# RG-LRU gate products as half-height tiles, and attention scores of two key sets in one product

## The chip, the cores and the metric

The kernel runs on one NeuronCore of one Trainium2 chip. The metric is the device time of one execution in microseconds, the median of three runs. All data are float32. PE is the matrix engine, ACT, DVE and POOL are the scalar, vector and general engines, SP issues the DMAs.

## The reference, cut to what matters

Two layers of a hybrid decoder over 256 tokens, 1024 wide. A layer has a mixer (sparse attention, an RG-LRU branch, an SSD branch, all fed by one input projection) and a large expert stage. Two things are touched by the change.

```python
# RG-LRU: 16 heads of 64 channels, two gates, each with a 64x64 matrix of its own
xh = xc.reshape(B, S, LRU_HEADS, LRU_BLOCK)
r = jax.nn.sigmoid(jnp.einsum('bshi,hij->bshj', xh, w_r).reshape(B, S, LRU_WIDTH) + b_r)
i = jax.nn.sigmoid(jnp.einsum('bshi,hij->bshj', xh, w_i).reshape(B, S, LRU_WIDTH) + b_i)
# attention: scores of the same query against the keys of two branches (selected, window)
s_s = jnp.einsum('bqghd,bgqnld->bghqnl', qb, kg) * SCALE
s_w = jnp.einsum('bqghd,bkgd->bghqk', qb, kw) * SCALE
```

With 256 tokens all four blocks of 64 keys are selected, and the window of 512 covers everything, so both branches see all keys under the causal mask, each with keys of its own.

## The kernel before, in words

One program writes out, for each engine, the order of its instructions by hand; semaphores join the engines. Nothing is planned at run time: an engine that waits holds up all that stands behind it on that engine.

**Dense products.** Weights come in pieces of 128x2048 over a ring of four. ACT rounds each piece to a high part (`split_hi`, L353), DVE takes the rest (`split_lo`, L361), and PE makes three products per 128-deep step (L370 to L372), 48 per piece ("a unit", 5.7 us of PE). ACT empties the unit's PSUM bank (`take`, L968) and right behind it makes the next piece's high part (`next_hi`).

**Attention stage (about 120 to 285 us in layer 0, 1214.7 us later in layer 1).** There are 16 attention units n: t = 0 or 1 (128 queries each), i = 0 to 7 (a head of each of the two groups). For each n:
- PE `scores(n)` (L732 to L744) multiplies the query head of both groups g with both key sets b. Group g has its 64 channels in partitions 64g to 64g+63, so a product uses half of PE's rows; the result goes to bank 2+g. With t = 0 there are 128 keys, with t = 1 there are 256.
- DVE `row_max(n)` (L1492, L1496), ACT `exps(n)` (L1066, four of them), DVE `coefficients(n)` (L1502, L1503), POOL's product (L1210).
- PE `turn(n)` (L757, transposes), ACT `take_turned(n)` (L1074; for i = 0 also L1077), for t = 1 also DVE (L1513), PE `attend(n)` (L780, L784), which waits for these copies.

In round n of the loop at L817 PE does turn(n-1), scores(n+1), a unit as filler, then attend(n-1); ACT in the same round (L1116) does take_turned(n-1), exps(n+1), the filler's copy and the next high part.

**The LRU gates** are woven into this. `lru_gates(pair)` (L788 to L799) makes tiles f = 2 pair and 2 pair + 1 of 128 channels (two heads each). For a tile there are two products, one per gate, each with a 128x128 weight that holds the two heads' 64x64 matrices on its diagonal and zeros elsewhere, side by side in one bank: bank 5 for even f, bank 0 or 1 of the fillers for odd f. Pairs 0 and 1 stand after scores(0) and scores(1); pairs 2 and 3 stand behind the fillers of rounds 4 and 5, right before attend(3) and attend(4). ACT's `lru_sigmoid(pair)` (L1083 to L1092) empties them with four sigmoids of 128x256, after exps(0), exps(1) and behind the fillers' high parts of rounds 4 and 5. The even tile is free for the next pair by `s_lgev`, the odd one by `s_evac`, the counter by which the fillers' banks come free too (`room`). Behind two pairs each, DVE goes on with `lru_log` (L1526), ACT with `lru_exp` (L1096 to L1098), DVE with `lru_mult` (L1533, L1534), ACT with `lru_root` (L1102), DVE with the scan.

**Small weights.** `smw` holds biases, the gate weights `w_lru` and others; two DMAs per layer bring it, for layer 1 in the middle of layer 0's expert stage.

In the trace a float32 product leaves two records (of a pass each), so "x8" at L797 or L741 is four products. "64*128" in a row of PE is the part of the array, rows by columns, that the instruction uses.

Of the kernel before, what the change touches and what calls it, by code (L numbers as in the profile page):

```python
# [23 lines left out]
ACT = mybir.ActivationFunctionType  # L24
# [6 lines left out]
P = 128  # L31
D = 1024
S = 256
L = 2
NT = S // P
KT = D // P
DH = 64
G = 2
# [31 lines left out]
HALF_LRU = 4  # L70
# [6 lines left out]

_vec = {}
_at = 0
for _name, _n in (("conv_w", 32), ("conv_b", 8), ("b_r", 8), ("b_i", 8), ("lam", 8),  # L80
                  ("xconv_w", 48), ("xconv_b", 12), ("ssm_g", 8), ("pe", 32)):
    _vec[_name] = (_at, _at + _n)
    _at += _n
VEC = _at
LRU_W = 2 * KT * P
W2 = 2 * 2 * DH
SMALL = VEC + LRU_W + W2

# [100 lines left out]
def trunk(nc, x_in, pos_tok, pos_row, const, wstream, small, rows, mix_row, ffn_row, subkeys, xstream, out):  # L189
    V, A, PE, PO = nc.vector, nc.scalar, nc.tensor, nc.gpsimd  # L190
    with ExitStack() as ctx:
# [7 lines left out]
        bank = [banks[:, 512 * i:512 * (i + 1)] for i in range(8)]  # L199
# [29 lines left out]
        s_proj, s_evac = sem("unit_multiplied"), sem("unit_taken")  # L229
# [56 lines left out]
        def layer_programs(layer):  # L286
# [6 lines left out]
            def past(s):  # L293

                return layer * PER_LAYER[s.name]
# [113 lines left out]
            with mix:  # L409
# [9 lines left out]
                smw = sb("smw", [P, SMALL], F32, mix)  # L419
# [36 lines left out]
                def vec(name):  # L456
                    return smw[:, _vec[name][0]:_vec[name][1]]

                w_lru = smw[:, VEC:VEC + LRU_W].rearrange("p (j f c) -> p j f c", j=2, f=KT)
                w2 = smw[:, VEC + LRU_W:SMALL].rearrange("p (j k c) -> p j k c", j=2, k=2)  # L460


                mid = ExitStack()
                with mid:
# [79 lines left out]
                    def lru_bank(f):  # L544
                        return bank_of(lru_place(f)) if f % 2 else bank[5]
# [41 lines left out]
                    def mixer_tensor(pe):  # L587
# [144 lines left out]
                        def scores(n):  # L732
                            t, i = units[n]
                            nk = (t + 1) * P
                            if i == 0:
                                pe.wait_ge(s_cmask, past(s_cmask) + 2 * t + 2)
                            elif n:
                                pe.wait_ge(s_sctk, past(s_sctk) + 2 * n)
                            for b in range(2):
                                for g in range(G):  # L740
                                    mm = PE.matmul(bank[2 + g][:, b * nk:(b + 1) * nk],  # L741
                                                   qT[g * DH:(g + 1) * DH, i, t * P:(t + 1) * P],
                                                   kT[g * DH:(g + 1) * DH, b, 0:nk], start=True, stop=True)
                            mm.then_inc(s_sc, 1)  # L744

                        def turn(n):
# [41 lines left out]
                        def lru_gates(pair):  # L788

                            pe.wait_ge(s_conv, past(s_conv) + pair // 2 + 1)  # L790
                            for f in (2 * pair, 2 * pair + 1):
                                if f % 2:
                                    room(lru_place(f))
                                elif pair:
                                    pe.wait_ge(s_lgev, past(s_lgev) + pair)
                                for j in range(2):
                                    mm = PE.matmul(lru_bank(f)[:, j * S:(j + 1) * S], w_lru[:, j, f, :], xcT[:, f, :],  # L797
                                                   start=True, stop=True)
                                mm.then_inc(s_lg, 1)  # L799

                        def xs_turned(n):

# [133 lines left out]
                    def mixer_scalar(act):  # L936
# [146 lines left out]
                        def lru_sigmoid(pair):  # L1083

                            if pair == 2:
                                act.wait_ge(s_lruh, past(s_lruh) + 1)
                            for f in (2 * pair, 2 * pair + 1):
                                j, o = f % HALF_LRU, lru_bank(f)
                                act.wait_ge(s_lg, past(s_lg) + f + 1)
                                A.activation(gate_r[:, j, :], o[:, 0:S], ACT.Sigmoid, bias=vec("b_r")[:, f:f + 1])  # L1090
                                A.activation(gate_i[:, j, :], o[:, S:2 * S], ACT.Sigmoid, bias=vec("b_i")[:, f:f + 1]
                                             ).then_inc(s_evac if f % 2 else s_lgev, 1)  # L1092

                        def lru_exp(half):
                            act.wait_ge(s_la, past(s_la) + half + 1)
# [1292 lines left out]
def _vectors(v):  # L2388

    return v.reshape(-1, P).T  # L2390


def _layout(a):
# [10 lines left out]
    for l in range(L):  # L2404
# [27 lines left out]
        for g in range(4):  # L2432
# [1 line left out]

        parts = {
            "conv_w": _vectors(a["lru_conv_w"][l]),
            "conv_b": _vectors(a["lru_conv_b"][l]), "b_r": _vectors(a["lru_b_r"][l]),
            "b_i": _vectors(a["lru_b_i"][l]), "lam": _vectors(a["lru_lambda"][l]),
            "xconv_w": _vectors(a["ssm_conv_w"][l]), "xconv_b": _vectors(a["ssm_conv_b"][l]),
            "ssm_g": _vectors(a["ssm_norm_g"][l]),  # L2440
            "pe": np.concatenate([_vectors(a["cmp_pe_k"][l]), _vectors(a["cmp_pe_v"][l])], 1),
        }
        for name, v in parts.items():
            small[l, :, _vec[name][0]:_vec[name][1]] = v
        wl = np.zeros((P, 2, KT, P), np.float32)
        for j, name in enumerate(("lru_w_r", "lru_w_i")):
            for h in range(16):
                o = (h % 2) * 64
                wl[o:o + 64, j, h // 2, o:o + 64] = a[name][l, h]
        small[l, :, VEC:VEC + LRU_W] = wl.reshape(P, -1)  # L2450
        small[l, :, VEC + LRU_W:] = np.concatenate([_tiles(a["cmp_k_w2"][l]), _tiles(a["cmp_v_w2"][l])], 1)
        rows[l] = np.concatenate([a["ssm_dt_bias"][l], a["ssm_a_log"][l], a["ssm_d"][l], a["q_norm_g"][l], a["k_norm_g"][l]])
# [26 lines left out]
```

## Time and profile before

| | |
|---|---|
| median of 3 runs | 2446.38 us (2446.32 to 2447.46) |
| the profiled execution's own time | 2446.36 us |
| its span | 2444.6 us |
| PE busy | 2407.7 us, 98% |
| DVE busy | 1754.2 us, 72% |
| ACT busy | 1398.8 us, 57% |
| POOL busy | 771.6 us, 32% |
| L797 (LRU gate products), all records | x64, median 379 ns each |
| L741 (scores), all records | x256, median 374 ns each |
| L1090 and L1091 (gate sigmoids) | x16 and x16, 474 and 476 ns |

The profile is one execution. "Busy" of PE includes the tail of each product, which runs beside the next one, so the time that a product really takes from PE is read from the distance between starts, or from the chain of work. Shares over the whole span say little of a stage that takes 7% of it; the stage's own rows are further down.

### The profile page before, as it was taken

Reading aid. Unit: us, or ns where it says so; the run is one execution under the profiler, and the core shown is the slowest. Engines: PE = TensorE matmul, PEld = TensorE weight load, DVE = VectorE, ACT = ScalarE, POOL = GpSimd, SP = SyncE. Lnnn points to the kernel's source line nnn. Section 1 sums busy time; section 2 is a strip of 40 time slices with the busy share of each in tenths; the row PEclk is TensorE's granted clock in tenths of the full one; section 3 lists DMA queues with packets and bytes.
Section 4 is the critical chain, followed back from the end, with each engine's and each line's share of the span. In section 5 each row is a group of like instructions: output and inputs, shape, how many; then the busy total and the mean of one; then the engine's idle time right before and its main releaser. Section 6 shows DMA issues by size and latency. Waiting matters only on the chain.

```text
span 2444.6 us, 43423 instructions
## 1 busy us (share of the span) xinstructions
PE 2407.7 (98%) x17494; PEld 2231.9 (91%) x17494; DVE 1754.2 (72%) x2954; ACT 1398.8 (57%) x2062; POOL 771.6 (32%) x436
## 2 busy tenths in 40 slices
PE   8999999999999999999999999999999999999999
PEld 8899899999999988888798999999999999888887
DVE  6978776499389965555678886764994899655555
ACT  5587664444577754445555965644446777544444
POOL 0011300188898820000000122002888988100000
PEclk9999999999999999999999999999999999999999
DMA  6533235355544455566545333453555444555555
GB/s 248 213 132 122 104 138 199 120 183 183 179 159 161 158 185 192 194 216 232 181 182 204 121 133 104 142 184 133 187 183 175 163 156 164 183 196 191 196 191 172
DMA packets 95957, 419.24 MB, mean 171 GB/s; under 512 B 10768, under 2 KB 11152, under 8 KB 78864
## 3 DMA queue, kind: packets, MB, share of 16 engines
q1 hardware_dynamic: 95760, 416.47, 49.6%
q8 instruction: 141, 2.31, 0.4%
q14 instruction: 56, 0.46, 0.1%
HBM read 415.38 MB, written 1.05 MB: 170 GB/s over the span
## 4 chain that ended last, share of the span: by engine, by line
PE 90%; DVE 4%; DMA 3%; ACT 2%; POOL 1%; issue 0%; SPq 0%; DVEq 0%; ACTq 0%
PE banks L2073 27%; PE banks L370 18%; PE banks L371 18%; PE banks L372 18%; PE banks L2055 2%; DMA xr<-in_xstream 1%; DMA ring<-in_wstream 1%; DVE ring_lo L361 1%; PE banks L780 1%; PE banks L741 1%; PE banks L757 1%; PE banks L1914 1%; POOL xr_lo L1772 1%; PE banks L797 1%; PE banks L879 1%; PE banks L892 1%
## 5 line engine op out<-in xcount | busy, mean ns | idle before, releaser
L1767 ACT ACTIVATE xr_hi<-xr 128x1024 fp32r<-128x1024 f32 x512 | 541.1, 1057 | 538.2 <-DMA xr<-in_xstream 537.8
L1772 POOL TENSOR_TENSOR xr_lo<-xr,xr_hi 128x1024 fp32r<-128x1024 f32 x256 | 620.8, 2430 | 399.1 <-ACT xr_hi L1767 398.5
L370 PE MATMUL banks<-featH,xr_hi 128*128 128x256 f32 x2048 | 575.8, 281 | 0.9 <-POOL xr_lo L1772 0.8
L371 PE MATMUL banks<-featL,xr_hi 128*128 128x256 f32 x2048 | 576.0, 281 | 0.0
L372 PE MATMUL banks<-featH,xr_lo 128*128 128x256 f32 x2048 | 575.4, 281 | 0.0
L1772 DVE TENSOR_TENSOR xr_lo<-xr,xr_hi 128x1024 fp32r<-128x1024 f32 x256 | 313.6, 1225 | 301.1 <-ACT xr_hi L1767 300.7
L370 PEld LDWEIGHTS banks<-featH,xr_hi 128*128 128x128 f32 x2048 | 385.7, 188 | 1.8 <-issue 1.3
L372 PEld LDWEIGHTS banks<-featH,xr_lo 128*128 128x128 f32 x2048 | 386.0, 188 | 0.0
L371 PEld LDWEIGHTS banks<-featL,xr_hi 128*128 128x128 f32 x2048 | 385.7, 188 | 0.0
L370 PE MATMUL banks<-featH,ring_hi 128*128 128x256 f32 x1232 | 353.2, 287 | 5.7 <-DVE ring_lo L361 4.5
L371 PE MATMUL banks<-featL,ring_hi 128*128 128x256 f32 x1232 | 347.4, 282 | 0.0
L372 PE MATMUL banks<-featH,ring_lo 128*128 128x256 f32 x1232 | 347.1, 282 | 0.0
L361 DVE TENSOR_TENSOR ring_lo<-ring,ring_hi 128x2048 fp32r<-128x2048 f32 x120 | 274.1, 2287 | 67.9 <-ACT ring_hi L353 65.6
L2073 PE MATMUL banks<-xr_hi,p_hi 128*128 128x512 f32 x1024 | 316.0, 390 | 2.6 <-DVE acts_lo L2305 1.6
L1210 POOL TENSOR_TENSOR tok_z<-tok_z,rst 128x512 f32<-128x512 f32 (+1 forms) x32 | 50.9, 1591 | 843.2 <-DVE rst L1503 843.2
L2073 PE MATMUL banks<-xr_lo,p_hi 128*128 128x512 f32 x1024 | 315.4, 389 | 0.0
L2073 PE MATMUL banks<-xr_hi,acts_lo 128*128 128x512 f32 x1024 | 315.2, 389 | 0.0
L353 ACT ACTIVATE ring_hi<-ring 128x2048 fp32r<-128x2048 f32 x120 | 229.2, 1910 | 106.1 <-PE banks L372 72.2
L370 PEld LDWEIGHTS banks<-featH,ring_hi 128*128 128x128 f32 x1232 | 233.7, 190 | 14.5 <-issue 9.5
L371 PEld LDWEIGHTS banks<-featL,ring_hi 128*128 128x128 f32 x1232 | 233.6, 190 | 0.1
L372 PEld LDWEIGHTS banks<-featH,ring_lo 128*128 128x128 f32 x1232 | 233.4, 189 | 0.0
L2073 PEld LDWEIGHTS banks<-xr_hi,p_hi 128*128 128x128 f32 x1024 | 191.5, 188 | 44.6 <-DVE acts_lo L2305 3.3
(354 smaller groups left out, 4101.2 us busy)
## 6 DMA issues: line engine op xcount, KB each, us to landing
xr<-in_xstream SPq DMA_DIRECT2D x512, 512.0 KB, 3.3
ring<-in_wstream SPq DMA_DIRECT2D x128, 1024.0 KB, 4.8
smw<-in_small SPq DMA_DIRECT2D x4, 617.0 KB, 9.8
first<-in_wstream SPq DMA_DIRECT2D x4, 512.0 KB, 7.8
first<-in_wstream SPq DMA_DIRECT2D x2, 1024.0 KB, 8.2
subk<-in_subkeys SPq DMA_DIRECT2D x2, 1024.0 KB, 7.1
x<-in_x SPq DMA_DIRECT2D x2, 512.0 KB, 6.4
big<-in_mix_row SPq DMA_DIRECT2D x2, 512.0 KB, 5.5
```

Source lines behind the costliest of these rows:

```text
L353: A.activation(hi, w, ACT.Copy).then_inc(s_hi, 1)
L361: V.tensor_tensor(lo, w, hi.bitcast(F32), ALU.subtract).then_inc(s_lo, 1)
L370: PE.matmul(o, s_hi_lo[0], m_hi_lo[0], start=first, stop=False)
L371: PE.matmul(o, s_hi_lo[0], m_hi_lo[1], start=False, stop=False)
L372: return PE.matmul(o, s_hi_lo[1], m_hi_lo[0], start=False, stop=last)
L741: mm = PE.matmul(bank[2 + g][:, b * nk:(b + 1) * nk], qT[g * DH:(g + 1) * DH, i, t * P:(t + 1) * P], kT[g * DH:(g + 1) * DH, b, 0:nk], sta ...
L757: tr = PE.transpose(bank[4 + k][:, j * P:(j + 1) * P], sc[:, n % 2, j, k * P:(k + 1) * P], ident)
L1210: PO.tensor_tensor(sc[:, n % 2, :, 0:nk], sc[:, n % 2, :, 0:nk], over(rst[:, n % 2, 2, :], nk), ALU.mult).then_inc(s_scaled, 1)
L1767: A.activation(xr_hi[:, m % XR], xr[:, m % XR], ACT.Copy).then_inc(s_xhi, 1)
L1772: (PO if m < NKEY else V).tensor_tensor(xr_lo[:, m % XR], xr[:, m % XR], xr_hi[:, m % XR].bitcast(F32), ALU.subtract).then_inc(s_xlo_pool ...
L2055: mm = PE.matmul(gate_bank(g)[:, 2 * j * P:2 * (j + 1) * P], hots(g)[:, j, 0, :], hots(g)[:, j, 1:3, :], start=True, stop=True)
L2073: mm = PE.matmul(bank[2 * t + h][:], p, w[:, m % XR, h * 512:(h + 1) * 512], start=first_one and i == 0, stop=last and i == NKEY - 1)
```

## The change

Two edits and their data.

1. `scores(n)`: for each group one product over both key sets (2 x 128 or 2 x 256 columns) takes the place of two.
2. `lru_gates(pair)`: the weight of a tile is now, for head h, its 64 rows by 128 columns: first the 64 columns of gate r, then those of gate i. Head h of tile f is one product on half of PE's rows, h = 0 and h = 1 in turn. Head h of both tiles of the pair goes to one bank (h = 1 to bank 5, h = 0 to the fillers' bank). Both waits for banks now stand in front of all four products, and the pair is announced once, by 2. In the result, gate r stands in partitions 0 to 63 and gate i in 64 to 127, so `lru_sigmoid` has eight sigmoids of 64x256 for a pair, four for h = 1 (then `s_lgev`) and four for h = 0 (then `s_evac`), after one wait for the pair.
3. The gate weights take 1024 columns of `smw` in place of 2048, and both biases come as one table of 16 columns.

```diff
--- before.py
+++ after.py
@@ -77,12 +77,12 @@
 
 _vec = {}
 _at = 0
-for _name, _n in (("conv_w", 32), ("conv_b", 8), ("b_r", 8), ("b_i", 8), ("lam", 8),
+for _name, _n in (("conv_w", 32), ("conv_b", 8), ("b_gate", 16), ("lam", 8),
                   ("xconv_w", 48), ("xconv_b", 12), ("ssm_g", 8), ("pe", 32)):
     _vec[_name] = (_at, _at + _n)
     _at += _n
 VEC = _at
-LRU_W = 2 * KT * P
+LRU_W = KT * P
 W2 = 2 * 2 * DH
 SMALL = VEC + LRU_W + W2
 
@@ -456,7 +456,7 @@
                 def vec(name):
                     return smw[:, _vec[name][0]:_vec[name][1]]
 
-                w_lru = smw[:, VEC:VEC + LRU_W].rearrange("p (j f c) -> p j f c", j=2, f=KT)
+                w_lru = smw[:, VEC:VEC + LRU_W].rearrange("p (f c) -> p f c", f=KT)
                 w2 = smw[:, VEC + LRU_W:SMALL].rearrange("p (j k c) -> p j k c", j=2, k=2)
 
 
@@ -736,11 +736,9 @@
                                 pe.wait_ge(s_cmask, past(s_cmask) + 2 * t + 2)
                             elif n:
                                 pe.wait_ge(s_sctk, past(s_sctk) + 2 * n)
-                            for b in range(2):
-                                for g in range(G):
-                                    mm = PE.matmul(bank[2 + g][:, b * nk:(b + 1) * nk],
-                                                   qT[g * DH:(g + 1) * DH, i, t * P:(t + 1) * P],
-                                                   kT[g * DH:(g + 1) * DH, b, 0:nk], start=True, stop=True)
+                            for g in range(G):
+                                mm = PE.matmul(bank[2 + g][:, 0:2 * nk], qT[g * DH:(g + 1) * DH, i, t * P:(t + 1) * P],
+                                               kT[g * DH:(g + 1) * DH, :, 0:nk], start=True, stop=True)
                             mm.then_inc(s_sc, 1)
 
                         def turn(n):
@@ -793,10 +791,12 @@
                                     room(lru_place(f))
                                 elif pair:
                                     pe.wait_ge(s_lgev, past(s_lgev) + pair)
-                                for j in range(2):
-                                    mm = PE.matmul(lru_bank(f)[:, j * S:(j + 1) * S], w_lru[:, j, f, :], xcT[:, f, :],
+                            for f in (2 * pair, 2 * pair + 1):
+                                for h in range(2):
+                                    mm = PE.matmul(lru_bank(2 * pair + 1 - h)[:, f % 2 * S:(f % 2 + 1) * S],
+                                                   w_lru[h * DH:(h + 1) * DH, f, :], xcT[h * DH:(h + 1) * DH, f, :],
                                                    start=True, stop=True)
-                                mm.then_inc(s_lg, 1)
+                            mm.then_inc(s_lg, 2)
 
                         def xs_turned(n):
 
@@ -1084,12 +1084,14 @@
 
                             if pair == 2:
                                 act.wait_ge(s_lruh, past(s_lruh) + 1)
-                            for f in (2 * pair, 2 * pair + 1):
-                                j, o = f % HALF_LRU, lru_bank(f)
-                                act.wait_ge(s_lg, past(s_lg) + f + 1)
-                                A.activation(gate_r[:, j, :], o[:, 0:S], ACT.Sigmoid, bias=vec("b_r")[:, f:f + 1])
-                                A.activation(gate_i[:, j, :], o[:, S:2 * S], ACT.Sigmoid, bias=vec("b_i")[:, f:f + 1]
-                                             ).then_inc(s_evac if f % 2 else s_lgev, 1)
+                            act.wait_ge(s_lg, past(s_lg) + 2 * pair + 2)
+                            for h in (1, 0):
+                                for f in (2 * pair, 2 * pair + 1):
+                                    o, b = lru_bank(2 * pair + 1 - h)[:, f % 2 * S:(f % 2 + 1) * S], vec("b_gate")[:, 8 * h + f:8 * h + f + 1]
+                                    for rows_of, dst in ((slice(0, DH), gate_r), (slice(DH, P), gate_i)):
+                                        taken = A.activation(dst[h * DH:(h + 1) * DH, f % HALF_LRU, :], o[rows_of], ACT.Sigmoid,
+                                                             bias=b[rows_of])
+                                taken.then_inc(s_lgev if h else s_evac, 1)
 
                         def lru_exp(half):
                             act.wait_ge(s_la, past(s_la) + half + 1)
@@ -2434,19 +2436,20 @@
 
         parts = {
             "conv_w": _vectors(a["lru_conv_w"][l]),
-            "conv_b": _vectors(a["lru_conv_b"][l]), "b_r": _vectors(a["lru_b_r"][l]),
-            "b_i": _vectors(a["lru_b_i"][l]), "lam": _vectors(a["lru_lambda"][l]),
+            "conv_b": _vectors(a["lru_conv_b"][l]),
+            "b_gate": np.concatenate([a[n][l].reshape(KT, 2, DH).transpose(2, 1, 0).reshape(DH, 2 * KT)
+                                      for n in ("lru_b_r", "lru_b_i")]), "lam": _vectors(a["lru_lambda"][l]),
             "xconv_w": _vectors(a["ssm_conv_w"][l]), "xconv_b": _vectors(a["ssm_conv_b"][l]),
             "ssm_g": _vectors(a["ssm_norm_g"][l]),
             "pe": np.concatenate([_vectors(a["cmp_pe_k"][l]), _vectors(a["cmp_pe_v"][l])], 1),
         }
         for name, v in parts.items():
             small[l, :, _vec[name][0]:_vec[name][1]] = v
-        wl = np.zeros((P, 2, KT, P), np.float32)
+        wl = np.zeros((P, KT, P), np.float32)
         for j, name in enumerate(("lru_w_r", "lru_w_i")):
             for h in range(16):
                 o = (h % 2) * 64
-                wl[o:o + 64, j, h // 2, o:o + 64] = a[name][l, h]
+                wl[o:o + 64, h // 2, 64 * j:64 * (j + 1)] = a[name][l, h]
         small[l, :, VEC:VEC + LRU_W] = wl.reshape(P, -1)
         small[l, :, VEC + LRU_W:] = np.concatenate([_tiles(a["cmp_k_w2"][l]), _tiles(a["cmp_v_w2"][l])], 1)
         rows[l] = np.concatenate([a["ssm_dt_bias"][l], a["ssm_a_log"][l], a["ssm_d"][l], a["q_norm_g"][l], a["k_norm_g"][l]])
```

## Rows read from the trace of the kernel before

**Rows 1.** The page, parts 1 and 4.

```profile
PE 2407.7 (98%) x17494; PEld 2231.9 (91%) x17494; DVE 1754.2 (72%) x2954; ACT 1398.8 (57%) x2062; POOL 771.6 (32%) x436
...
PE 90%; DVE 4%; DMA 3%; ACT 2%; POOL 1%; issue 0%; SPq 0%; DVEq 0%; ACTq 0%
```

**Rows 2.** Windows: us; PE, PEld, DVE, ACT, POOL busy (x); PEclk; DMA share; GB/s.

```profile
139.00:168.00 29.00, 28.98 (x264) 27.01 (x263) 26.32 (x48) 26.49 (x56) 4.17 (x4) 1.00 0.34 120
```

**Rows 3.** The chain of work: start us, us, what.

```profile
138.81 0.64 PE banks L741 x8
...
169.16 1.73 PE banks L797 x8
...
208.33 1.06 PE banks L741 x8
```

**Rows 4.** PE's timeline: start us, us, engine, line, what [idle before <-releaser].

```profile
127.06 0.27 PE L372 MATMUL banks<-featH,ring_lo 128*128 128x256 f32 x1
127.27 0.38 PE L741 MATMUL banks<-kT,qT 64*128 64x128 f32 x2
...
145.25 0.33 PE L780 MATMUL banks<-lxT,tok_kv 128*64 128x128 f32 x2
...
153.26 0.33 PE L780 MATMUL banks<-lxT,tok_kv 128*64 128x128 f32 x2
...
195.46 0.33 PE L780 MATMUL banks<-lxT,tok_kv 128*64 128x128 f32 x2
```

**Rows 5.** ACT's timeline, the sigmoids of pair 0 and the copy behind them.

```profile
132.62 0.48 ACT L1090 ACTIVATE big<-banks,smw 128x256 f32<-128x256 f32 x1
...
133.71 0.48 ACT L1091 ACTIVATE big<-banks,smw 128x256 f32<-128x256 f32 x1
135.62 0.60 ACT L968 ACTIVATE xbcT<-banks 128x512 f32<-128x512 f32 x1 [1.43 <-PE banks L372]
```

**Rows 6.** ACT's timeline, copies that PE waits for and idle times of ACT.

```profile
144.22 0.41 ACT L1077 ACTIVATE lxT<-banks 120x256 f32<-120x256 f32 x1
...
152.63 0.58 ACT L1074 ACTIVATE lxT<-banks 128x512 f32<-128x512 f32 x1
...
168.22 0.40 ACT L1066 ACTIVATE tok_z<-tok_z,rst 128x128 f32<-128x128 f32 x1 [2.60 <-DVE rst L1496]
...
178.85 0.60 ACT L968 ACTIVATE big<-banks 128x512 f32<-128x512 f32 x1 [0.37 <-PE banks L372]
...
188.49 0.60 ACT L968 ACTIVATE big<-banks 128x512 f32<-128x512 f32 x1 [0.91 <-PE banks L372]
...
193.63 0.59 ACT L1074 ACTIVATE lxT<-banks 128x512 f32<-128x512 f32 x1
```

**Rows 7.** Groups of instructions by form, ACT, 40 to 290 us.

```profile
L1026 ACT ACTIVATE xbcC<-banks 64x128 f32<-64x128 f32 x8 | 2.2, 270 | 0.1
...
L995 ACT ACTIVATE tok_kv<-banks 128x128 f32<-128x128 f32 x1 | 0.3, 277 | 2.0 <-PE banks L664 2.0
```

**Rows 8.** DVE's timeline.

```profile
153.41 1.22 DVE L1533 SCALAR_TENSOR_TENSOR big<-xbcC,big 128x1024 f32<-128x1024 f32 x1
...
186.22 0.87 DVE L1526 SCALAR_TENSOR_TENSOR big<-big,sp_x,reset_log 128x256 f32<-128x256 f32 x2
...
203.45 0.69 DVE L1519 COPY tok_q<-banks 128x512 f32<-128x512 f32 x1 [3.49 <-PE banks L784]
```

**Rows 9.** POOL's timeline.

```profile
191.21 3.02 POOL L1210 TENSOR_TENSOR tok_z<-tok_z,rst 128x512 f32<-128x512 f32 x1 [10.37 <-DVE rst L1503]
```

**Rows 10.** Windows again, with the granted clock (PEclk).

```profile
414.80:421.60 6.80, 4.84 (x42) 4.63 (x41) 4.18 (x4) 5.05 (x10) 0.00 (x0) 1.00 0.87 318
421.60:428.40 6.80, 4.97 (x22) 4.58 (x23) 5.17 (x7) 3.22 (x4) 0.00 (x0) 0.50 0.31 131
...
93.90:100.70 6.80, 5.36 (x48) 3.74 (x45) 5.02 (x9) 6.04 (x6) 0.00 (x0) 1.00 0.89 312
```

**Rows 11.** PE's timeline, the end of its longest gap.

```profile
422.87 1.97 PE L1882 MATMUL banks<-cst,h_tok 128*128 128x128 f32 x8 [3.23 <-DVE h_tok L1851]
```

## The prediction

> **What bounds the kernel now.** The page comes first: PE is busy 98% of the span and holds 90% of the chain that ended last [rows 1]. So the first guess is that PE time taken away is time won. The windows of the edited stretch correct it: between 139 and 168 us PE is full, but so is ACT, 26.49 of 29.00 us [rows 2]. The chain, PE's timeline, ACT's timeline and DVE's are therefore read side by side over 126 to 203 us. The reader should see there who waits for whom: ACT's copy `take_turned(1)` (L1074) starts at 152.63, lasts 0.58, and PE's `attend(1)` (L780) starts at 153.26, 0.05 after it [rows 4, 6]. ACT already sets PE's pace at that point. The second layer repeats all of it 1214.7 us later.
>
> **PE, gate products.** Now a pair of tiles costs 8 records (each fp32 product is two) one after the other, 1.73 us or 0.216 each [rows 3]. The changed products have the shape of the t=1 scores, 64*128 with 256 columns. Those take 1.06 for 8 records [rows 3]: two halves of the array run together, 4 rounds of 0.216, and 0.2 is left over. That 0.2 is the change of tile shape: the last full-height product starts at 127.06 and the first half-height one at 127.27, 0.21 where 0.12 is the rhythm, and its own load, 0.1, is in front of it [rows 4]. So a pair falls from 1.73 to 4 x 0.216 = 0.86, a saving of 0.87. Pairs 0 and 1 stand behind scores of the same half height, so their switch only moves to the other side. Pairs 2 and 3 stand between a full-height unit and L780 and get one switch more: 0.67 each. Per layer PE needs 2 x 0.87 + 2 x 0.67 = 3.1 us less.
>
> **PE, scores.** With 128 columns 8 records take 0.64 [rows 3], four rounds of 0.11 and the 0.2 of the switch; afterwards 4 records make two rounds of 0.216: 0.63. With 256 columns 4 x 0.216 becomes 2 x 0.43, the same 1.06. The products halve, the streamed columns do not. I take 0.01 for each of 32 `scores`, under 0.3 us in all, and by bounds nothing to 0.02 each.
>
> **ACT, sigmoids.** The two gates of a head now come out in different partitions, so each 128-partition sigmoid becomes two of 64. Four follow each other at (133.71 - 132.62) / 3 = 0.363 us [rows 5]. Half the partitions cost the same: 64x128 took 270 ns and 128x128 277 ns [rows 7]. A pair costs ACT 4 x 0.363 = 1.45 us more, 5.8 per layer. Bounds: 0.35 to 0.38 each.
> The Trainium skill, "TensorEngine Tiling (Array Packing)", Performance Considerations (PSUM Bottleneck), says that tiling speeds TensorE up but not the emptying of PSUM, which may become the bottleneck; its Overview promises up to 2x for a contraction of 64. By the table alone this change gives 2 x 3.1 = 6.2 us; by the other rule ACT decides, and the rows of ACT have to be walked.
>
> **Loads.** `smw` shrinks by 1024 columns, 0.52 MB per layer, in the same number of DMAs; no wait in the profile names it, so I take nothing (bound: 3 us once, 0.52 MB at the 171 GB/s of the page, if something waited for it).
>
> **The walk through one layer.** Shifts against before, + is later.
> 1. Pair 0: its sigmoids start at 132.62 as before (ACT was busy until then) and end 1.45 later. ACT then idled 1.43 for PE [rows 5]; that idle time takes it all. ACT's next copy comes at 135.53, -0.09. PE at -0.87.
> 2. Pair 1 on PE writes the bank that pair 0's last sigmoid leaves at 132.62 + 7 x 0.363 + 0.48 = 135.64. PE, back early, waits 0.5 for it. PE now -1.2.
> 3. Pair 1's sigmoids have no idle time behind them: ACT is +1.37 (1.45 - 0.09). The copies before `attend(0)` (the last, L1077, 144.22 and 0.41 long [rows 6]) end at 146.0. PE arrives at 145.25 - 1.17 = 144.08 [rows 4] and waits 1.9 us, +0.8.
> 4. `attend(1)` waits for L1074 as it does now: +1.37. All that pairs 0 and 1 saved is gone.
> 5. DVE: `lru_mult` (L1533, 153.41 [rows 8]) waits for ACT's three L1096 to L1098 and is +0.8; the row maximum that `exps(5)` waits for comes +0.8, so of ACT's +1.37 its idle 2.60 before 168.22 [rows 6] takes back 0.6.
> 6. Pair 2: PE +1.37 - 0.67 = +0.7; ACT +0.75 + 1.45 = +2.2, less the idle 0.37 before 178.85 [rows 6]. Pair 3: PE +0.7 - 0.67 = +0.03; ACT +1.8 + 1.45 less 0.91 before 188.49 [rows 6], +2.3 at `take_turned(6)` (193.63): done at 196.5.
> 7. `attend(6)` started at 195.46 [rows 4]; now at 196.52: **+1.06**. The other thing that PE needs here is ahead: `lru_log(1)` (L1526, 186.22 [rows 8]) waits for pair 3's last sigmoid and shifts DVE by +1.3, so POOL's last product ends at 191.21 + 3.02 + 1.3 = 195.6 [rows 9], before `turn(7)` at 197.3. Behind it ACT idles for PE again and DVE waits for PE (3.49 before 203.45 [rows 8]), so the 1.06 goes through to the end of the layer.
> Two layers: +2.1. The profiled execution took 2446.36 (span 2444.6 and 1.8 around it), the median is 2446.38, so the forecast is **2448.5 us**, with 0.2% (4.9 us) as what this measurement can tell from no change. Its own range: the sigmoid bounds and 0.3 us of error in each of the two layers' meetings give 2447 to 2450.
>
> **Rivals.**
> A. *The clock falls in the new stall.* PE stood idle for 3.23 us before 422.87, and after the first 2.0 us of it (6.80 - 4.84 in 414.8 to 421.6) the granted clock went from 1.00, 2.4 GHz, to 0.50, 1.2 GHz, for 6.8 us; a gap of 1.44 (6.80 - 5.36 in 93.9 to 100.7) left it at 1.00 [rows 10, 11]. The 1.9 us stall of step 3 resembles the first more than the second. If it costs the clock, 6.8 us of PE do 3.4 us of work right after `attend(0)`: `attend(1)` comes +4.0 instead of +1.37. ACT then has to wait for that unit and is +2.9, pairs 2 and 3 add 2 x 1.45 less some 0.9 of idle, `take_turned(6)` is +4.9 instead of +2.3 and `attend(6)` +3.7. Both layers: +7.4, 2453.8, slower; one layer alone: +4.8, 2451.1. It decides if the stall is as long as the walk makes it; at 1.4 us it should not. Speaking against it: the fall that the trace shows came in a gap that was longer in the end. Chance 0.28 for both, 0.12 for one.
> B. *ACT's surplus is hidden*, as rows 1 alone suggest: PE keeps 3.1 per layer, 2440.2, faster. Against it: 26.49 of 29.00 and the 0.05 us before `attend(1)`. Chance 0.05.
> C. *The halves do not overlap*, so the change does not do what it says: PE then saves nothing and pays the two switches. No big stall arises (0.8 at `attend(0)`), the ACT terms stay, and PE's +1.37 of step 4 grows by 0.2 twice: +1.8, 2449.9. Against it: L741 with the same shape does overlap. Chance 0.05.
> D. `attend(6)` is met with less loss than walked (DVE and ACT absorb more): between 0 and +1.06 per layer, 2446.5. Chance 0.10.
>
> **How the numbers follow.** Forecast 0.40, A 0.40, B 0.05, C 0.05, D 0.10. Beyond 2451.3 counts as slower: both-layer A and 0.05 of the single one, 0.33. Below 2441.5: B, 0.05. The rest, 0.62, is within 0.2%. The range drops B and the last of A: 2445.5 to 2454.3.
>
> **What would show it.** L797's records in pairs, 0.9 us for 8; sigmoids x64 instead of x32 at about 0.36; a new PE idle of 1.9 us before L780 at 144 us, released by ACT; idle before L780 at 154 and 196 us; ACT's idle times at 135, 178 and 188 us gone; PEclk below 1.00 near 148 us only with A. The prediction is wrong if PE reaches 203 us early, if a 64-partition sigmoid is much shorter than 0.36, or if PE's stalls stand elsewhere.

## The result, and the profile after

The changed kernel takes **2458.85 us** (median of 5 runs, 2455.75 to 2462.36) where the kernel before took 2446.38 beside it (2445.84 to 2447.46): ratio 1.005, 95% interval 1.0036 to 1.0064. It is slower by 12.5 us, against a forecast of 2448.5 and a range that ended at 2454.3. Both were wrong. A second set of runs of the same kernel gave 2458.46 (first of the experiments).

The profiled execution took 2455.75 us. Page of the changed kernel, parts 1 and 4, as in [rows 1]:

```profile
PE 2403.2 (98%) x17366; PEld 2217.1 (90%) x17366; DVE 1755.9 (72%) x2954; ACT 1416.9 (58%) x2094; POOL 772.2 (31%) x436
...
PE 86%; ACT 5%; DVE 4%; DMA 2%; issue 1%; POOL 1%; SPq 0%; DVEq 0%; ACTq 0%
```

PE has less to do (2403.2 for 2407.7) and yet the end comes later: ACT's share of the chain went from 2% to 5%. Windows of the changed kernel, with the columns of [rows 2]; the first is the window of [rows 2] itself, the others frame the two stalls of layer 0 and layer 1:

```profile
139.00:168.00 29.00, 25.86 (x202) 22.76 (x201) 24.19 (x41) 28.05 (x59) 3.12 (x3) 0.88 0.26 86
...
139.30:146.10 6.80, 4.59 (x39) 4.38 (x37) 3.98 (x7) 6.64 (x18) 1.04 (x1) 1.00 0.18 45
146.10:152.90 6.80, 5.87 (x30) 4.59 (x31) 6.66 (x15) 6.77 (x14) 1.04 (x1) 0.50 0.27 112
...
1361.20:1368.00 6.80, 3.65 (x36) 3.14 (x37) 5.63 (x8) 6.63 (x14) 0.65 (x1) 1.00 0.44 157
1368.10:1374.90 6.80, 6.80 (x45) 6.16 (x44) 6.20 (x12) 6.80 (x14) 1.04 (x1) 0.75 0.00 0
```

ACT fills 28.05 of 29.00 us, PE 25.86 where it filled all 29.00. And TensorE's granted clock falls to 0.50, 1.2 GHz, for a whole window in layer 0 and for half of one in layer 1 (mean 0.75). The PE timeline of the changed kernel (L796 are the gate products, L778 is `attend`) shows the stalls:

```profile
135.44 1.13 PE L796 MATMUL banks<-xcT,smw 64*128 64x256 f32 x8 [1.28 <-ACT big L1092]
...
147.03 1.12 PE L778 MATMUL banks<-lxT,tok_kv 128*64 128x128 f32 x8 [3.14 <-ACT lxT L1077]
...
157.58 0.66 PE L778 MATMUL banks<-lxT,tok_kv 128*64 128x128 f32 x8
...
192.78 0.66 PE L778 MATMUL banks<-lxT,tok_kv 128*64 128x128 f32 x8 [1.39 <-ACT lxT L1074]
...
201.34 0.66 PE L778 MATMUL banks<-lxT,tok_kv 128*64 128x128 f32 x8 [1.42 <-ACT lxT L1074]
```

The longest waits of PE from 120 to 290 us (who waited for whom: us in total, how often, the longest) name the same culprits. What was an idle time of ACT before is now one of PE:

```profile
PE banks L778 <- ACT lxT L1077: 3.1, 1, 3.1
PE banks L778 <- ACT lxT L1074: 3.0, 3, 1.4
PE banks L796 <- ACT big L1092: 1.3, 1, 1.3
```

**The row that explains it** is in ACT's timeline of the changed kernel:

```profile
131.45 3.85 ACT L1092 ACTIVATE big<-banks,smw 64x256 f32<-64x256 f32 x8
135.32 0.60 ACT L968 ACTIVATE xbcT<-banks 128x512 f32<-128x512 f32 x1
...
142.14 3.85 ACT L1092 ACTIVATE big<-banks,smw 64x256 f32<-64x256 f32 x8
146.01 0.60 ACT L1074 ACTIVATE lxT<-banks 128x512 f32<-128x512 f32 x1
146.51 0.38 ACT L1077 ACTIVATE lxT<-banks 120x256 f32<-120x256 f32 x1
...
200.71 0.58 ACT L1074 ACTIVATE lxT<-banks 128x512 f32<-128x512 f32 x1
```

and in its groups by form, 120 to 290 us:

```profile
L1092 ACT ACTIVATE big<-banks,smw 64x256 f32<-64x256 f32 x32 | 15.0, 469 | 0.5
```

In such a row stand the busy time, the mean duration in ns and the idle time before. One sigmoid of 64 partitions lasts 469 ns, one of 128 lasted 474 to 476. So far as forecast. But eight of them last 3.85 us: they start (3.85 - 0.47) / 7 = 0.483 us apart, each only after the one before has ended. The wide ones started 0.363 apart: the next began 0.11 before the last was done [rows 5]. A pair costs ACT 8 x 0.483 - 4 x 0.363 = **2.4 us more, not 1.45**.

Behind it DVE and POOL are late as well. The rows of the changed kernel that answer to [rows 8, 9]:

```profile
192.13 1.67 DVE L1528 SCALAR_TENSOR_TENSOR big<-big,sp_x,reset_log 128x256 f32<-128x256 f32 x4 [2.90 <-ACT big L1092]
```

```profile
197.15 3.02 POOL L1212 TENSOR_TENSOR tok_z<-tok_z,rst 128x512 f32<-128x512 f32 x1 [10.90 <-DVE rst L1505]
```

`lru_log(1)`, which DVE started at 186.22, now waits 2.90 for pair 3's last sigmoid, and POOL's last product starts at 197.15 instead of 191.21. Neither is what PE waits for: its waits of over 1 us from 120 to 290 us are for ACT alone, and DVE holds it up once, for 0.5, with a low part.

**Where the time went.** I compare the start of the same copy, the k-th high part, in both traces. At 128 us the changed kernel is 1.18 us early, from 203 us to the end of the stage 5.88 late: the stage costs 7.06 in layer 0. In layer 1 the shift goes from +3.55 to +9.49: 5.94. Together 13.0. A lead of 0.7 to 1.3 at 128 us appears in every kernel run below, also where nothing but ACT's order differs, so it says only that the profiled execution of before lost about 1 us there. Between the two stages, in layer 0's expert stage above all, the changed kernel made up 2.3 us; another execution of it (the next run) lost 1.3 there. So the two profiled executions differ by only 9.4 us in all, and a median over runs is a safer sum than one trace: +12.5.

### The profile page after: what moved, and what is told of

Read it like the earlier page. It is cut to its first block, busy times and chain, and to the rows that moved or that the text cites. A ratio compares the mean times of both kernels' runs of the same rounds, so it can differ in the third digit from the quotient of the medians.

```text
span 2454.0 us, 43201 instructions
## 1 busy us (share of the span) xinstructions
PE 2403.2 (98%) x17366; PEld 2217.1 (90%) x17366; DVE 1755.9 (72%) x2954; ACT 1416.9 (58%) x2094; POOL 772.2 (31%) x436
## 4 chain that ended last, share of the span: by engine, by line
PE 86%; ACT 5%; DVE 4%; DMA 2%; issue 1%; POOL 1%; SPq 0%; DVEq 0%; ACTq 0%
PE banks L2075 27%; PE banks L370 17%; PE banks L372 17%; PE banks L371 17%; PE banks L2057 2%; ACT big L1092 1%; ACT ring_hi L353 1%; DMA xr<-in_xstream 1%; DMA ring<-in_wstream 1%; DVE ring_lo L361 1%; POOL xr_lo L1774 1%; PE banks L778 1%; PE banks L1916 1%; ACT tok_z L1066 1%; PE banks L879 1%
```

## The experiments

Times are medians, with a ratio to the kernel before that ran beside them (its medians were 2446.87, 2446.64 and 2446.39, 21 or 22 runs each). "The stage" is by how much the shift of the high parts against the trace of before changes between 128 and 203 us (in layer 1, 1214.7 us later). A diff is against the changed kernel unless it says "before".

### Again, and each edit alone

The changed kernel unaltered:

> The changed kernel once more, unaltered, beside the next three on one chip. By all theories 1.0036 to 1.0064 of the kernel before, some 2456 to 2461 us; in its trace the LRU stretch (from the copy at 127.9 us of before to that at 203.1) is 5.9 to 7.1 us longer per layer, of which 0.7 to 2 are the low clock.

2458.46, ratio 1.0045 (1.0031 to 1.0059). The stage costs 5.9 in either layer, and the clock falls in both, for 3.4 us each time.

Before with the scores edit alone:

```diff
-                            for b in range(2):
-                                for g in range(G):
-                                    mm = PE.matmul(bank[2 + g][:, b * nk:(b + 1) * nk],
...
+                            for g in range(G):
+                                mm = PE.matmul(bank[2 + g][:, 0:2 * nk], qT[g * DH:(g + 1) * DH, i, t * P:(t + 1) * P],
```

> The kernel before with the edit of the scores alone. Two rounds of 0.43 take the place of four of 0.216, so a scores step takes 0.63 where it took 0.64 and 1.06 where it took 1.06: no difference that can be measured, 0 to 0.3 us less. Rival: longer streams save the starts of half the products, 0.1 us each of 32, 3 us less.

2446.8, ratio 1.0002 (0.9993 to 1.0011): nothing, as forecast. Half the records, the same streamed columns.

The change without its scores edit (the diff above, the other way round):

> The change without its scores edit, so with the kernel before's four products for each scores(n). Theory: the scores edit is worth nothing in either kernel, so this is the change's own time, 2457 to 2460, with the same stall of about 3.1 us before attend(0) and the clock's fall behind it. Rival: the scores edit matters where ACT is the bound (its results come earlier or later to DVE): over 1.5 us away from the change.

2458.16, ratio 1.005 (1.0036 to 1.0063). PE's timeline has the same stall:

```profile
147.26 0.66 PE L780 MATMUL banks<-lxT,tok_kv 128*64 128x128 f32 x8 [3.13 <-ACT lxT L1079]
```

The loss is that of the gates edit, all of it. This trace holds one thing more. The stall before `attend(0)` is 3.13 us in both layers, but the granted clock fell behind it in layer 0 only (0.50 for 3.4 us). In layer 1 it stayed at 1.00:

```profile
1368.17 0.66 PE L780 MATMUL banks<-lxT,tok_kv 128*64 128x128 f32 x8 [3.13 <-ACT lxT L1079]
```

```profile
1361.80:1368.60 6.80, 3.67 (x36) 3.50 (x36) 5.33 (x10) 6.62 (x14) 1.04 (x1) 1.00 0.35 129
1368.60:1375.40 6.80, 6.80 (x64) 6.34 (x60) 6.66 (x12) 6.79 (x14) 1.04 (x1) 1.00 0.07 28
```

The stage costs 5.97 in layer 0 and 5.01 in layer 1. Without any fall of the clock it costs 5.0.

### Is it ACT, or PE's new tiles?

Before, PE untouched, each sigmoid in two halves:

```diff
-                                A.activation(gate_r[:, j, :], o[:, 0:S], ACT.Sigmoid, bias=vec("b_r")[:, f:f + 1])
...
+                                for at in (slice(0, DH), slice(DH, P)):
+                                    A.activation(gate_r[at, j, :], o[at, 0:S], ACT.Sigmoid, bias=vec("b_r")[at, f:f + 1])
...
```

The two sigmoids of gate i are split in the same way.

> The kernel before, all PE products as they were, with each of the 16 gate sigmoids of a layer as two of 64 partitions, lower half, then upper half; correct output. Theory ACT: the eight sigmoids of a pair start 0.48 apart and lengthen ACT by 2.4 us a pair as in the change; PE has no time to give back, and attend(5) and attend(6) are bound by ACT's copies as in the change, so it costs 4 to 6 us per layer: 2455 to 2459 us, as slow as the changed kernel though PE does all that it did before. Rival PE: the loss sits in the new products and shape switches; then this kernel is within 3 us of before.

2457.93, ratio 1.0043 (1.0029 to 1.0056). Without any change on PE the loss is there, with a stall before `attend(0)` and one before `attend(6)` in PE's timeline and the fall of the clock behind the first (6.8 us in layer 0, 3.4 in layer 1):

```profile
146.96 1.12 PE L780 MATMUL banks<-lxT,tok_kv 128*64 128x128 f32 x8 [2.90 <-ACT lxT L1077]
...
201.60 0.66 PE L780 MATMUL banks<-lxT,tok_kv 128*64 128x128 f32 x8 [1.43 <-ACT lxT L1074]
```

That PE has nothing to give back here makes no difference to the end: where the fall lasts 3.4 us, the stage costs 5.98 here and 5.94 in the changed kernel (layer 1 of each). ACT sets the end in both.

The counterpart: the change's products with four wide sigmoids. Those read both halves of a tile at once, so gates and channels are mixed up and the output values are others:

```diff
-                            for h in (1, 0):
+                            for h, dst in ((1, gate_r), (0, gate_i)):
...
-                                    for rows_of, dst in ((slice(0, DH), gate_r), (slice(DH, P), gate_i)):
-                                        taken = A.activation(dst[h * DH:(h + 1) * DH, f % HALF_LRU, :], o[rows_of], ACT.Sigmoid,
-                                                             bias=b[rows_of])
+                                    taken = A.activation(dst[:, f % HALF_LRU, :], o, ACT.Sigmoid, bias=b)
```

> The changed kernel, with its eight sigmoids of 64 partitions per pair replaced by four of 128 over the same banks, so that gates and channels are mixed up (the output's values change, the amount of work does not). Theory ACT: the changed kernel's half-height products are as fast as forecast, and the time is lost by ACT's extra work (eight sigmoids 0.48 apart instead of four 0.36 apart, 2.4 us per pair), by PE's stalls that follow from it and by the low clock after the longest of them. Then this kernel has no stall over 1.5 us before attend(0), the granted clock stays at 1.00 in the stage, and it takes about 2444 us: ACT is as long as before the change, so PE's gain of pairs 0 and 1 is lost again at attend(1), that of pairs 2 and 3 (1.2 us per layer) stays. Rival PE: half-height products and more shape switches cost the time or the clock by themselves; then it stays at 2455 or more.

2442.44, ratio 0.9986 (0.9977 to 0.9995). The stage gains 2.3 in each layer, more than the 1.2 expected; no wait before an `attend` is over 0.53 us. The same with ACT's copies ahead, of which the last part tells:

> The change with four sigmoids of 128x256 for a pair (gates and channels mixed up, so the output values are others) and the copies of take_turned ahead of the sigmoids and of lru_exp. It prices the PE part of the change with nothing on ACT against it. Theory: the remaining small stalls of PE in the run with four wide sigmoids (0.3 to 0.5 each) go, and PE keeps most of its 3.1 us per layer: 2440 to 2442. Rival (what is left in that run is not ACT's order, but the bank that pair 1 waits for, or DVE): the same as that run, 2442 to 2444.

2438.25, ratio 0.9967 (0.9955 to 0.9979); the stage gains 3.3 in each layer. That is the price of the PE part of the change when nothing stands against it, and the walk had 3.1 for it. The whole kernel gains 8.1, below the expected 2440 to 2442; the 1.5 beyond 2 x 3.3 lies outside the stage, and no run explains it. The chain of work of this kernel holds the durations that the prediction took from L741:

```profile
126.08 0.63 PE banks L740 x4
126.71 0.86 PE banks L796 x8
...
134.09 0.86 PE banks L796 x8
```

### Why a half sigmoid does not overlap the next

Pair 0 as in the change. Pair 1 takes the two tiles' same partitions one after the other. Pairs 2 and 3 write into the partitions that they read, which puts values in other places (pair 2 in alternation, pair 3 grouped):

```diff
+                                steps = crossed if pair == 0 else sorted(crossed, key=lambda s: s[1].start)
+                                if pair >= 2:
+                                    steps = [(f, src, (gate_i, gate_r)[h]) for f in (0, 1) for src in (low, high)]
+                                if pair == 3:
+                                    steps.sort(key=lambda s: s[1].start)
```

> The changed kernel with another order or placing of the eight sigmoids in each pair, to read how far apart they start. Pair 0: as in the change. Pair 1: same sources and targets, but two with the same partitions follow each other. Pair 2: source and target partitions the same (gates mixed up, the output's values change), halves alternating. Pair 3: the same, and two with the same partitions follow each other. Theory narrow: a 64-partition activation does not overlap the next one, 0.48 apart in all four pairs. Rival crossed: writing to other partitions than one reads from prevents the overlap, 0.36 in pairs 2 and 3. Rival alternating: going from one half to the other prevents it, every second distance 0.36 in pairs 1 and 3.

ACT's timeline of it, pairs 0 to 3 in order of time:

```profile
131.88 3.87 ACT L1099 ACTIVATE big<-banks,smw 64x256 f32<-64x256 f32 x8
...
142.59 3.38 ACT L1099 ACTIVATE big<-banks,smw 64x256 f32<-64x256 f32 x8
...
176.08 3.88 ACT L1099 ACTIVATE big<-banks,smw 64x256 f32<-64x256 f32 x8
...
187.16 3.38 ACT L1099 ACTIVATE big<-banks,smw 64x256 f32<-64x256 f32 x8
```

This is one execution, of 2457.57 us. Both grouped pairs take 3.38, both alternating ones 3.87 and 3.88, whether the result crosses to other partitions or not. The single starts of pair 1 are 0.373 and 0.47 apart in turn: 0.373 where the next sigmoid has the same 64 partitions, 0.47 where it goes to the other 64. So it is the change of partition range that stops the overlap. In pairs 0 and 1 four sigmoids in a row write the same partitions, so a change of the range that is read is enough. The changed kernel alternates at every step.

The kernel before has the same distance 50 us ahead of the stage. Its ACT timeline, copies that write partitions 0 to 63 (L1026) and 64 to 127 (L1030) in turn, each L1030 reading the partitions that the L1026 before it read:

```profile
75.65 0.27 ACT L1026 ACTIVATE xbcC<-banks 64x128 f32<-64x128 f32 x1
75.94 0.27 ACT L1030 ACTIVATE xbcC<-banks 64x128 f32<-64x128 f32 x1
76.22 0.28 ACT L1026 ACTIVATE xbcC<-banks 64x128 f32<-64x128 f32 x1
76.50 0.27 ACT L1030 ACTIVATE xbcC<-banks 64x128 f32<-64x128 f32 x1
```

0.27 long and 0.28 to 0.29 apart: no overlap. Here the written range changes at every step; copies of this size that keep their range stand nowhere beside them for comparison. Those were the rows under the group from which I took only the 270 ns [rows 7].

### What the fall of the clock costs

The change without its scores edit gave one answer: a fall of 3.4 us costs 5.97 - 5.01 = 0.96. A second way is to keep PE busy. 24 products without a purpose, into a bank that is free there, fill PE's stall before `attend(0)`:

```diff
+                            if n == 1:
+                                for _ in range(24):
+                                    PE.matmul(bank[6][:, S:2 * S], featH[:, 0, 0:P], featH[:, 0, :], start=True, stop=True)
```

> The changed kernel with 24 idle products of 128x256 (2.8 us at full clock, results not used) on PE in front of attend(0), where it stands still for 3.1 us. Theory ACT with clock: the granted clock stays at 1.00 behind attend(0), attend(1) then waits only for its copy and starts about 2 us earlier, and the kernel takes 2454 to 2456.5 us against 2458.9 of the changed one. Rival: the low clock costs nothing since ACT sets the pace anyway; then the time stays at 2458 to 2460.

2458.34, ratio 1.0055 (1.004 to 1.007). In its trace the clock stays at 1.00. Two rows of PE's timeline (its L1080 is the changed kernel's L1077), and the windows in which the changed kernel had 0.50 and 0.75:

```profile
147.11 0.66 PE L778 MATMUL banks<-lxT,tok_kv 128*64 128x128 f32 x8 [0.28 <-ACT lxT L1080]
...
155.59 0.66 PE L778 MATMUL banks<-lxT,tok_kv 128*64 128x128 f32 x8 [0.51 <-ACT lxT L1077]
```

```profile
146.10:152.90 6.80, 6.52 (x58) 5.67 (x57) 6.66 (x15) 6.77 (x14) 1.04 (x1) 1.00 0.29 123
1368.10:1374.90 6.80, 6.80 (x56) 6.30 (x56) 6.45 (x11) 6.79 (x14) 1.04 (x1) 1.00 0.01 5
```

`attend(1)` comes at 155.59 instead of 157.58, and the stage costs 5.00 instead of 7.06 in layer 0, 5.00 instead of 5.94 in layer 1. So the fall costs **2.1 and 0.9 us in the trace**, about in the proportion of the 6.8 and 3.4 us that it lasts. In the medians this can't be seen (2458.34 against 2458.46 and 2458.85, each with 4 or 5 runs that spread over 4.6 to 6.6 us), and the 2454 to 2456.5 expected did not come; by total time alone the experiment is inconclusive.

### Can the gain be had?

Same partitions in a row, as in pair 1 above, and in each round the copies of `take_turned` ahead of the sigmoids and of `lru_exp`, so that PE gets what it waits for first:

```diff
-                                for f in (2 * pair, 2 * pair + 1):
...
-                                    for rows_of, dst in ((slice(0, DH), gate_r), (slice(DH, P), gate_i)):
+                                for rows_of, dst in ((slice(0, DH), gate_r), (slice(DH, P), gate_i)):
+                                    for f in (2 * pair, 2 * pair + 1):
...
+                        take_early(0)
...
-                            take_turned(n - 1)
+                            take_early(n - 1)
```

> The changed kernel with two edits on ACT alone: the two sigmoids with the same partitions follow each other (0.37 and 0.47 apart in turn, 0.5 us less per pair), and the copies that PE waits for (take_turned of units 0, 1, 4, 5, 6) come ahead of the sigmoids and of the three exponentials behind a half; correct output. Theory ACT order: PE is no longer held up at attend(0), attend(5) and attend(6), the clock stays at 1.00 in the stage, and PE's 3.1 us per layer come through in part: 2441 to 2446 us, faster than the kernel before. Rival ACT sum: ACT's extra 1.9 us per pair (7.7 per layer) eats the idle time that it had and holds PE up elsewhere; then 2447 to 2452.

2449.8, ratio 1.0012 (1.0003 to 1.0021), the stage costs 2.0 in each layer. Of the 12 us some 9 come back. The time is the rival's, 2447 to 2452, and PE's remaining waits in the stage are spread over several engines: in layer 0 0.80 for ACT before L796, 0.82 for ACT before an `attend`, 1.22 for POOL before a `turn` and 0.7 for DVE's low part. That all of them go back to ACT's sum is argued, not shown. The control, before with nothing but the copies ahead:

> The kernel before with nothing but the order on ACT changed: the copies of take_turned stand ahead of the sigmoids and of lru_exp. Control for the runs that have this order. Theory: in the kernel before PE hardly waits for these copies (0.05 us before attend(1)), so nothing is gained: within 0.1% of before, 2444 to 2448. Rival (the order is worth something by itself, and what the run with grouped sigmoids gave back is partly this): 2 us or more below before.

2446.15, ratio 1.0 (0.9991 to 1.0009). The order is worth nothing with before's sigmoids.

The other way is to keep the sigmoids wide. Before, with each 64x64 block on its own quarter of the array, so that heads and gates stay in place:

```diff
+                                for h, j in ((0, 0), (1, 1), (0, 1), (1, 0)):
+                                    at = slice(h * DH, (h + 1) * DH)
+                                    mm = PE.matmul(lru_bank(2 * pair + j)[at, f % 2 * S:(f % 2 + 1) * S],
+                                                   w_lru[at, j, f, at], xcT[at, f, :], start=True, stop=True)
```

> The kernel before, with each gate product as two 64x64 products on the diagonal quarters of the array (the heads of a tile side by side, gate r to bank 5, gate i to the fillers' bank), so that a gate fills all 128 partitions and ACT keeps its four sigmoids; correct output. Theory ACT: PE needs 0.9 us instead of 1.7 for a pair, ACT is as long as before, so the time is that of e3_four_wide, about 2444 us (2443 to 2446), faster than both kernels. Rival PE: smaller tiles cost more, 2450 or more. Rival quarters: the two quarters do not overlap, a pair costs 8 products of 0.43 = 3.4 us and the kernel is 2 to 5 us slower than before.

2448.27, ratio 1.0009 (1.0 to 1.0018), not the 2443 to 2446 expected. PE's timeline: as long as the full-height products of before (1.73), with a switch of tile shape on top.

```profile
126.67 1.94 PE L797 MATMUL banks<-xcT,smw 64*64 64x256 f32 x16
```

That was my error. The blocks on the diagonal use only two of the four quarters. Two at a time, with twice as many products as the change has, is 8 rounds of 0.216: nothing saved.

So the last kernel sends the four blocks of a tile to all four quarters (block h, j to the columns of h XOR j). Gate r keeps two wide sigmoids, gate i comes out with its heads swapped and needs four halves, grouped; the copies go ahead:

```diff
+                                for h, j in ((0, 0), (1, 1), (0, 1), (1, 0)):
+                                    at, to = (slice(n * DH, (n + 1) * DH) for n in (h, h ^ j))
+                                    mm = PE.matmul(lru_bank(2 * pair + j)[to, f % 2 * S:(f % 2 + 1) * S],
+                                                   w_lru[at, j, f, at], xcT[at, f, :], start=True, stop=True)
```

> The kernel before with each 64x64 block (head h, gate j) as a product of its own on a quarter of the array, all four quarters in use: the four products of a tile follow each other on four different quarters. Gate r comes out with its heads in place, so it keeps two sigmoids of 128x256; gate i comes out with its heads swapped and needs four of 64x256, two and two of the same partitions. The copies of take_turned go ahead of the sigmoids and of lru_exp. Theory (ACT decides, the array could do more at once): if four quarters run together, a pair's 16 records take 4 rounds of 0.216, 0.86 plus the switch, as in the change; ACT pays 2 x 0.48 + 2 x 0.37 + 2 x 0.48 less 4 x 0.363, about 0.9 per pair in place of 2.4, no stall of PE over 1 us: the stage ends 1 to 2 us ahead of before in each layer, 2443 to 2446. Rival (only two products at a time): 1.86 us per pair, as in the quarter-tile run, and ACT's 0.9 on top: nothing gained, 2447 to 2450.

**2443.38, ratio 0.9985 (0.9976 to 0.9994): 3.0 us less than the kernel before**, and 15 less than the changed one. PE's timeline and ACT's:

```profile
126.72 1.09 PE L797 MATMUL banks<-xcT,smw 64*64 64x256 f32 x16
```

```profile
131.43 0.84 ACT L1097 ACTIVATE big<-banks,smw 128x256 f32<-128x256 f32 x2
132.29 1.67 ACT L1103 ACTIVATE big<-banks,smw 64x256 f32<-64x256 f32 x4
```

Sixteen records in 1.09 instead of 1.94: four quarters do work at once. The Trainium skill, "TensorEngine Tiling (Array Packing)", Key Properties, says that different tiles can load and multiply in parallel, and these two rows agree, provided that the tiles are different ones. ACT needs 2.53 for a pair where the change needs 3.85 and before needed 1.57. The stage gains 1.7 to 1.8 in each layer, inside the expected 1 to 2. One wait before an `attend` is left between 130 and 165 us, 0.69 for ACT.

## Why the prediction was wrong

The waits came where the forecast's walk put them, and rival A's fall of the clock came on top. One term of the sum, ACT's, was far too small.

- **PE, gate products.** Right: 0.86 for 8 records, 3.1 us forecast per layer, 3.3 measured with wide sigmoids and the copies ahead (the scores edit is in it with about 0.1).
- **PE, scores.** Right: 0.63 after 0.64, and nothing in the total.
- **ACT, sigmoids: the step that failed.** I priced a pair at 4 x 0.363 = 1.45 us more. I took 0.363 between starts for the halves as well, with bounds of 0.35 to 0.38, because their *durations* were alike (270 and 277 ns). Duration said nothing of spacing. The runs show 0.483, outside the bounds, 2.41 us more for a pair, and 9.6 per layer instead of 5.8.
- **Step 2.** PE waits 1.28 for the bank of pair 0, not 0.5: the same cause, 7 x (0.483 - 0.363) = 0.84 later.
- **Step 3.** ACT is 0.89 late after pair 0 (2.41 less the idle 1.43 and 0.09), then 3.3. The stall before `attend(0)` is 3.14, not 1.9: the surplus grew from 1.37 to 3.3, and 0.8 of that had gone into step 2's wait.
- **Steps 4 to 7.** (Shifts against before, from 128 us on.) The walk repeated with that one number gives `attend(1)` +3.3. ACT at `take_turned(6)` is then 3.3 - 0.6 + (2.41 - 0.37) + (2.41 - 0.91) = +6.2 instead of +2.3, and `attend(6)` follows at 1.06 + 3.9 = +5.0. The kernel with the stall filled, in which the clock does not fall, has `attend(1)` at +3.4 and the stage at +5.00 in both layers, and so has layer 1 of the change without its scores edit (+5.01). The walk holds to 0.1 us at these two points once its input is put right. What it left out is that with ACT so late PE also waits 1.39 before `attend(5)` (192.78).
- **Rival A.** I gave the fall of the clock in both layers 0.28, with 2.6 us for each. It came in both and cost 2.1 and 0.9. The mis-sized term made the stall 3.14 us, not 1.9. That this is why the clock fell is not shown: a stall of 3.13 left it at 1.00, and waits of 2.56 and 2.16 were followed by a fall (last section).
- **The sum.** Two layers at +5.0 make 10.0: 2456.4. The clock adds 3.0 in the trace of the changed kernel and 1.9 in that of its second set of runs: 2459.4 and 2458.3; the medians are 2458.85 and 2458.46. Of my 10.4 us of error on the median, 7.9 (10.0 less the forecast 2.1) is the sigmoid term. The 2.5 left are about what the clock costs in the traces, but they stay unproven: with the stall filled the median was no lower.
- **Rivals B, C and D** are out: ACT's surplus wasn't hidden, the halves of the array do overlap, and `attend(6)` was met with more loss than walked, not less. The rule of the Trainium skill that the prediction weighed (its page "TensorEngine Tiling (Array Packing)", Performance Considerations: the emptying of PSUM may become the bottleneck) agrees with this trace in direction, with 2.4 us more on ACT against 0.87 less on PE for each of the first two pairs. Here the emptying did not only stay as long as it was, it got longer.

## What to carry to other kernels

Price a row of small instructions by the distance between their starts, in a stretch of the trace where they follow each other in the same pattern as the new code, and not by their duration. Before packing products into parts of the array, write down in which partitions each result comes out: here 3 us per layer won on PE split every sigmoid in two on an engine that was 91% busy. A layout that leaves one of the two gates in place (four different quarters), same-partition instructions in a row, and the copies that PE waits for first turned 12 us of loss into 3 of gain. The three were measured together: the last two without the first still lost 3 us, and the order of the copies alone was worth nothing.

## What the runs showed that I had not expected

- In these traces ACT overlaps a 64-partition sigmoid with the next by about 0.1 us only if both have the same partition range: 0.373 between starts against 0.47 to 0.48, for 64x256 from PSUM, each 0.46 to 0.47 long.
- Stalls of PE of about the same length cost differently. With 3.14 and 3.15 us (layers 0 and 1 of the changed kernel) the clock stood at 0.50 for 6.8 us and for 3.4. With 3.13 in the change without its scores edit it did so for 3.4 us in layer 0 and not at all in layer 1. With the 2.90 of the split sigmoids it fell too.
- Shorter gaps can do it, and again not always. In the run with diagonal quarters PE waited 2.16 us for a late high and low part, and the next window had half its time at 1.2 GHz (PE's timeline and windows of that kernel, then PE's timeline of the kernel with four different quarters). The longer wait and the fall together cost 2.8 us in that execution, 1.5 of them the fall, and have nothing to do with its edit. The kernel with four different quarters waited 2.17 at the same place and kept its clock at 1.00.

```profile
1316.16 0.36 PE L370 MATMUL banks<-featH,ring_hi 128*128 128x256 f32 x1 [2.16 <-DVE ring_lo L361]
```

```profile
1310.60:1317.40 6.80, 4.64 (x41) 3.40 (x37) 3.94 (x6) 5.63 (x6) 0.00 (x0) 1.00 0.86 311
1317.40:1324.20 6.80, 6.80 (x47) 6.62 (x46) 6.73 (x12) 3.06 (x4) 0.00 (x0) 0.75 0.34 140
```

```profile
1311.37 0.36 PE L370 MATMUL banks<-featH,ring_hi 128*128 128x256 f32 x1 [2.17 <-DVE ring_lo L361]
```

What decides between a gap that costs the clock and one that does not (1.44 us in [rows 10] didn't) stays open. Its length alone does not decide: 3.13 and 2.17 us left the clock at 1.00, 2.16 did not. No run here varied a gap's length by itself. What a fall costs (2.1 us for 6.8, 0.9 to 1.0 for 3.4 behind `attend(0)`) is shown in the traces and not in the totals.
